# Three passes over halves for six of eight output-projection blocks, and the first value-weight loads issued from ScalarE

## The chip, the cores and the metric

The kernel runs on the 8 cores of one Trainium2 chip. Every core computes 128 of the 1024 token rows of the result, from inputs that hold all the rows it needs; there is no exchange between cores. The metric is the device time of the slowest core in microseconds. All numbers of a trace are from one profiled execution, read on its slowest core (core 0) unless another core is named.

## The reference, cut to what matters

Two transformer blocks in float32 over x of 1024 tokens and 1024 features. The part around the change is the end of the first block:

```python
y_pool = pool_mixer(pool_v, pool_w[l], pool_scale[l]) * jax.nn.silu(pool_gate)
y_sb = stick_breaking_attention(...).reshape(B, S, SB_WIDTH)
y_sb = y_sb * jax.nn.silu(sb_gate)
y_mem = memory_attention(...) * jax.nn.silu(mem_gate)
mixed = jnp.concatenate([y_pool, y_sb, y_mem], axis=-1)
x = x + jnp.einsum('bse,ed->bsd', mixed, w_out[l])        # the first output projection
```

After it come, in the second block, an RMS norm, a projection to 4096 features with a short convolution and gates, its output projection, and a banded attention with its own output projection. The value projection of the first block (`sb_v`) stands at the very start of the kernel.

## The kernel before, in words

Features lie on the 128 partitions, tokens along the free dimension. Weights are cut into blocks of 128 output features, 512 KB each (`wall[b]`, 128 rows of 1024 floats): one block and one bank of PSUM make one output tile. The engines' programs are written out by hand and joined by semaphores.

- **Two ways to multiply.** A plain block multiplies the float32 weights with the float32 activations, one matmul instruction per chunk of 128 input features; the trace shows each as two records. A split block makes three matmuls in the type fp32r: high half of the weights by high half of the activations, high by low, low by high (`project`, L1702 to L1704). The high half is a copy to fp32r by ScalarE (`copy_hi`, recorded at L635), the low half is the difference between the float32 value and the high half (`weight_lo`, recorded at L487 on GpSimd). GpSimd's `weight_lo` reads both of its inputs from SBUF.
- **Blocks and slots.** `B_OUT1` to `B_OUT1 + 7` are the first output projection, `B_CONV` and on the 32 blocks of the next projection. From `B_OUT1` on, blocks lie in six slots of SBUF in turn (`OUT_SLOTS = (2, 3, 0, 1, 4, 5)`); the load of a block is issued by SyncE when the block that was last in its slot has been multiplied. `PLAIN` lists the blocks that are multiplied plain; all eight of `B_OUT1` are in it. `HALVES_TURN` counts the split blocks of a slot, for the semaphores.
- **The stage before the change.** The stick-breaking attention runs as 16 units; TensorE, ScalarE, VectorE and GpSimd do other work beside them (`beside`). GpSimd's last pieces are `gate(7)` (L504) and `attention_gate(3)` (L513), which finish the mixed activations `ybuf` of chunk 5; VectorE's last ones are `memory_out` (L1284) and `pool_out(0)`, `pool_out(1)` (L1252), which finish chunks 6, 7, 0 and 1; ScalarE's last one is `gate_act(7)` (L695).
- **The first output projection.** `out1(c)` (L1931) makes output tile `o{c}` over the eight chunks of `ybuf` in the order `MIX_ORDER = (2, 3, 4, 6, 7, 0, 5, 1)`. TensorE does the first four chunks of blocks 0 to 3 first (`early = 4`), then the rest of these four blocks, then blocks 4 to 7.
- **What follows each output tile.** VectorE adds the residual (L1496), ScalarE writes the high half of the next activations and keeps the sum (L940, L941), VectorE writes the low half (L1498), and ScalarE and VectorE square and sum (L934, L1486, L1489). TensorE's first block of `B_CONV` waits for the low half chunk by chunk (`h1_lo`).
- **The start.** SyncE issues the loads in the order of the code: `vecs`, the first half of the tokens of chunk 0, four loads of 64 KB with chunk 0 of the value weights (`first_weights(0)`, L398), the other half of the tokens, chunk 1 of the value weights, the tokens of chunk 1, and so on. ScalarE and VectorE split what has landed (L771, L766, L775, L1299, L1304), and TensorE multiplies chunk after chunk (L2072), 18 matmuls each, while the loads of later chunks run.

Of the kernel before, what the change touches and what calls it, by code (L numbers as in the profile page):

```python
# [5 lines left out]
F32 = mybir.dt.float32  # L6
F32R = mybir.dt.float32r
U32 = mybir.dt.uint32
ACT = mybir.ActivationFunctionType
ALU = mybir.AluOpType  # L10
# [4 lines left out]
P = 128  # L15
D = 1024
KC = D // P
# [5 lines left out]
W = BAND + CONV_HALO  # L23
# [5 lines left out]
PAIRS = 4  # L29
# [11 lines left out]
B_K, B_Q, B_V = (0, 7, 12, 17), (1, 8, 13, 18), (2, 10, 15, 20)  # L41
B_MEM = 3
# [5 lines left out]
B_OUT1 = 28  # L48
B_CONV = 36
# [10 lines left out]
SPLIT = B_K2  # L60
# [26 lines left out]
    SLOT_LAST[_b] = _same[-1] if _same else None  # L87


PLAIN = B_V + tuple(range(B_MEM, B_MEM + 4)) + tuple(range(B_OUT1, B_OUT1 + KC))  # L90
HALVES_TURN = [sum(SLOT[_a] == SLOT[_b] and _a not in PLAIN for _a in IN_ORDER[:IN_ORDER.index(_b) + 1])
               for _b in range(len(SLOT))]

# [50 lines left out]
    0, 8, 16, 24, 32, 40, 64, 66, 67, 68, 69, 70, 86, 88)  # L144

X_H1_HI, X_H1_LO, X_Y = 0, W, 2 * W
MIX_ORDER = (2, 3, 4, 6, 7, 0, 5, 1)
GATE_ORDER = (2, 3, 4, 6, 7, 5, 0, 1)
GATE_USE = ("sg0", "sg1", "sg2", "mg0", "mg1", "sg3", "pg0", "pg1")
# [43 lines left out]
def build(nc, xT, memT, wall, poolw, consts, vecs, gainq, cnt, win, rope, ropeq, out):  # L193
    ctx = ExitStack()
    with ctx:
# [6 lines left out]
        xh, xl = at("xh", 0, [KC, S], F32R), at("xl", 32, [KC, S], F32R)  # L202
# [3 lines left out]
        values = []  # L206
# [100 lines left out]
        def sig(name):  # L307
            if name not in sems:
                sems[name] = ctx.enter_context(nc.semaphore(name))
            return sems[name]  # L310
# [20 lines left out]
        def ready(eng, use):  # L331

            eng.wait_ge(sig(f"bank_ready{BANK[use]}"), TURN[use])
# [29 lines left out]
        def emptied(eng, use):  # L363

            eng.wait_ge(sig(f"bank_free{BANK[use]}"), TURN[use])

        @block.sync
        def _(sy):
# [22 lines left out]
            def tokens(k, part=slice(0, S)):  # L391
                done = "x_rest" if part.start else f"x_in{k}"
                sy.dma_start(xin[:, k, part], xT[:, k, part]).then_inc(sig(done), 16)

            def first_weights(k):

                for p in range(PAIRS):
                    sy.dma_start(values[2][:, p, k, :], wall[B_V[p]][:, P * k:P * k + P]).then_inc(sig(f"v_first{k}"), 16)  # L398
# [18 lines left out]

            sy.dma_start(vec[:, :], vecs).then_inc(sig("vec_in"), 16)

            tokens(0, slice(0, HALF))  # L420
            first_weights(0)
            tokens(0, slice(HALF, S))
            first_weights(1)
            tokens(1)
# [56 lines left out]
        def _(pool):  # L481
# [140 lines left out]
                    gate(6)  # L622
            gate(7)
            attention_gate(3)
            for b in range(B_CONV, SPLIT):
                weight_lo(b)
            for g in range(4):
                sink_scale(g)
# [2 lines left out]
        def _(sc):  # L631
# [161 lines left out]
            def token_norm(a):  # L793
# [3 lines left out]
                emptied(sc, f"xnorm{a}")  # L797
                sc.activation(rbc[:, cols], rbc[:, cols], ACT.Exp, scale=-0.5).then_inc(sig("r_ready"), 1)

            sc.preload_act_table_set("natural_log_exp_and_others")  # L800
            sc.wait_ge(sig("vec_in"), 16)
            first_tokens_hi(0)
# [123 lines left out]
            output_low(UNITS // 2 - 1)  # L926
            gate_act(7)


            def square(c):  # L930

                sc.wait_ge(sig("h1_lo"), c + 1)
                x1 = bank(f"o{c}", slice(0, W))
                sc.activation(x1, x1, ACT.Square).then_inc(sig("sq1_ready"), 1)  # L934

            sc.preload_act_table_set("natural_log_exp_and_others")
            for c in range(KC):
                x1 = bank(f"o{c}", slice(0, W))
                sc.wait_ge(sig("x1_done"), c + 1)
                sc.activation(xl[:, c, X_H1_HI:X_H1_HI + W], x1, ACT.Copy, scale=vec[:, V_GA + c:V_GA + c + 1])  # L940
                sc.activation(xs[:, c, :], x1, ACT.Copy).then_inc(sig("x1_kept"), 1)  # L941
                if c:
                    square(c - 1)
                if KC <= c + LATE < KC + 4:
                    copy_hi(B_OUT1 + c + LATE)
            square(KC - 1)
# [141 lines left out]
        def _(ve):  # L1088
# [389 lines left out]
            pool_out(0)  # L1478
            pool_out(1)

            ve.wait_ge(sig("xs_in"), 16)
            def square_sum(c):
                ve.wait_ge(sig("sq1_ready"), c + 1)
# [196 lines left out]
        def _(pe):  # L1680
# [232 lines left out]
            def parts(t, hi, lo, width):  # L1913
                return (lambda k: t[:, k, hi:hi + width]), (lambda k: t[:, k, lo:lo + width])

            def out1(c, first=0, last=KC):
                b, use = B_OUT1 + c, f"o{c}"
                s = SLOT[b]
                for n in range(first, last):
                    k = MIX_ORDER[n]  # L1920
                    if n == 0:
                        pe.wait_ge(sig(f"w_in{s}"), 16 * SLOT_TURN[b])
                        open_bank(use)
                    if c == 0:
                        if k < 2:
                            emptied(pe, f"pm{k}")
                        elif k < 2 + PAIRS:
                            pe.wait_ge(sig("y_mixed"), k - 1)
                        else:
                            pe.wait_ge(sig("m_mixed"), k - 5)  # L1930
                    ins = pe.matmul(bank(use, slice(0, W)), wraw[s][:, k, :], ybuf[:, k, :], start=(n == 0),  # L1931
                                    stop=(n == KC - 1))
                if last == KC:
                    filled(ins, use)
# [186 lines left out]
            early = 4  # L2121
# [3 lines left out]
            pool_mix(1)  # L2125
            out1(1, 0, early)
            pe.wait_ge(sig("a_split"), 2 * UNITS)
            out1(2, 0, early)
            pe.wait_ge(sig("y_done"), 2 * PAIRS)
            out1(3, 0, early)  # L2130
            for c in range(4):
                out1(c, early, KC)
            for c in range(4, KC):
                out1(c)

            for c in range(KC):
# [247 lines left out]
```

## Time and profile before

| | us |
|---|---|
| median of 3 runs | 469.18 (468.65 to 470.41) |
| the profiled execution | 470.51 |
| its span on core 0, the slowest | 468.7 |
| spans of the eight cores | 465.6 to 468.7 |
| TensorE busy, core 0 | 453.4 (97%) |
| ScalarE, VectorE, GpSimd busy | 220.5, 212.2, 182.6 |

The profiled execution took 1.8 us more than its span: the span runs from the first to the last instruction of a core. "Busy" is the time covered by records of an engine. TensorE's records overlap, so that its pace is read from the starts of records and not from their durations. "Idle before" names the time an engine stood still ahead of an instruction, and what ended it.

### The profile page before, as it was taken

Reading aid. Unit: us, or ns where it says so; the run is one execution under the profiler, and the core shown is the slowest. Engines: PE = TensorE matmul, PEld = TensorE weight load, DVE = VectorE, ACT = ScalarE, POOL = GpSimd, SP = SyncE. Lnnn points to the kernel's source line nnn. Section 1 sums busy time; section 2 is a strip of 40 time slices with the busy share of each in tenths; the row PEclk is TensorE's granted clock in tenths of the full one; section 3 lists DMA queues with packets and bytes.
Section 4 is the critical chain, followed back from the end, with each engine's and each line's share of the span. In section 5 each row is a group of like instructions: output and inputs, shape, how many; then the busy total and the mean of one; then the engine's idle time right before and its main releaser. Section 6 shows DMA issues by size and latency. Waiting matters only on the chain.

```text
span 468.7 us, 7177 instructions; the slowest of 8 cores (465.6 to 468.7 us)
## 1 busy us (share of the span) xinstructions
PE 453.4 (97%) x2806; PEld 393.3 (84%) x2806; DVE 212.2 (45%) x397; ACT 220.5 (47%) x396; POOL 182.6 (39%) x114
## 2 busy tenths in 40 slices
PE   3799999999999999999999999999999999999997
PEld 2588878877788779778898899999999998788785
DVE  2588354435455467566643344333333221525322
ACT  4673563633425644887322555444444742335600
POOL 0004023303323205587710539988888820011300
PEclk9899999999999999999999999999999999999999
DMA  7990444132013023212743545555555599961001
GB/s 139 236 297 16 134 152 164 50 131 91 0 53 129 0 91 97 92 47 37 233 134 93 197 162 180 180 184 185 186 184 181 184 301 347 349 225 52 1 0 47
DMA packets 22602, 65.13 MB, mean 139 GB/s; under 512 B 3244, under 2 KB 7468, under 8 KB 22568
## 3 DMA queue, kind: packets, MB, share of 16 engines
q1 hardware_dynamic: 22568, 64.67, 43.2%
q8 instruction: 23, 0.38, 0.3%
q14 instruction: 11, 0.09, 0.1%
HBM read 62.04 MB, written 0.52 MB: 133 GB/s over the span
## 4 chain that ended last, share of the span: by engine, by line
PE 91%; DVE 3%; DMA 2%; issue 1%; ACT 1%; SPq 1%; DVEq 0%
PE ps L1702 15%; PE ps L1703 14%; PE ps L1704 14%; PE ps L2170 9%; PE ps L2072 9%; PE ps L1931 6%; PE ps L1730 3%; PE ps L1909 3%; PE ps L1760 3%; PE ps L1746 3%; DMA xin<-in_x 2%; PE ps L2155 1%; PE ps L2239 1%; PE ps L1714 1%; PE ps L1781 1%
## 5 line engine op out<-in xcount | busy, mean ns | idle before, releaser
L487 POOL TENSOR_TENSOR weights_a<-weights_in_a,weights_a 128x1024 fp32r<-128x1024 f32 x44 | 105.1, 2403 | 117.3 <-ACT weights_a L635 117.1
L1703 PE MATMUL ps<-xl,weights_a 128*128 128x258 f32 (+3 forms) x376 | 111.6, 297 | 0.0
L1703 PEld LDWEIGHTS ps<-xl,weights_a 128*128 128x128 f32 x376 | 71.1, 189 | 1.5
L1702 PE MATMUL ps<-xh,weights_a 128*128 128x258 f32 (+3 forms) x200 | 64.2, 321 | 0.0
L1704 PE MATMUL ps<-xh,weights_a 128*128 128x258 f32 (+3 forms) x200 | 61.8, 309 | 0.0
L635 ACT ACTIVATE weights_a<-weights_in_a 128x1024 fp32r<-128x1024 f32 x44 | 46.1, 1054 | 30.8 <-DMA weights_in_a<-in_w 30.8
L1702 PE MATMUL ps<-xl,weights_a 128*128 128x258 f32 (+1 forms) x176 | 50.0, 284 | 0.0
L1704 PE MATMUL ps<-xl,weights_a 128*128 128x258 f32 (+1 forms) x176 | 49.5, 281 | 0.0
L1134 DVE TENSOR_TENSOR split_a<-ps,split_a 128x512 fp32r<-128x512 f32 (+1 forms) x32 | 21.0, 656 | 56.2 <-ACT split_a L654 56.2
L2072 PE MATMUL ps<-weights_a,xh 128*128 128x512 f32 x128 | 35.5, 407 | 10.2 <-ACT weights_a L766 7.4
L1702 PEld LDWEIGHTS ps<-xh,weights_a 128*128 128x128 f32 x200 | 37.6, 188 | 7.1 <-issue 5.6
L1704 PEld LDWEIGHTS ps<-xh,weights_a 128*128 128x128 f32 x200 | 37.6, 188 | 2.1
L2072 PEld LDWEIGHTS ps<-weights_a,xh 128*128 128x128 f32 x128 | 25.0, 197 | 15.9 <-ACT weights_a L766 7.3
L654 ACT ACTIVATE split_a<-ps 128x512 fp32r<-128x512 f32 (+1 forms) x32 | 18.3, 572 | 37.8 <-PE ps L1746 37.5
L487 POOL TENSOR_TENSOR weights_b<-weights_in_b,weights_b 128x1024 fp32r<-128x1024 f32 x14 | 33.6, 2407 | 6.0 <-ACT weights_b L635 6.0
L1704 PEld LDWEIGHTS ps<-xl,weights_a 128*128 128x128 f32 x176 | 33.6, 191 | 0.0
L1702 PEld LDWEIGHTS ps<-xl,weights_a 128*128 128x128 f32 x176 | 33.2, 189 | 0.0
L1703 PE MATMUL ps<-xl,weights_b 128*128 128x256 f32 (+1 forms) x112 | 31.5, 282 | 0.0
L558 POOL TENSOR_TENSOR st<-st,sm 128x1024 f32<-128x1024 f32 x4 | 7.6, 1896 | 57.3 <-DVE sm L1635 57.3
L1702 PE MATMUL ps<-xl,weights_b 128*128 128x256 f32 (+1 forms) x80 | 22.8, 285 | 0.0
L635 ACT ACTIVATE weights_b<-weights_in_b 128x1024 fp32r<-128x1024 f32 x14 | 14.8, 1059 | 16.4 <-DMA weights_in_b<-in_w 16.4
L1704 PE MATMUL ps<-xl,weights_b 128*128 128x256 f32 (+1 forms) x80 | 22.5, 281 | 0.0
(275 smaller groups left out, 940.9 us busy)
## 6 DMA issues: line engine op xcount, KB each, us to landing
weights_in_a<-in_w SPq DMA_DIRECT2D x70, 512.0 KB, 4.5
weights_in_b<-in_w SPq DMA_DIRECT2D x20, 512.0 KB, 4.6
weights_in_c<-in_w SPq DMA_DIRECT2D x8, 512.0 KB, 10.1
xin<-in_x SPq DMA_DIRECT2D x7, 512.0 KB, 11.3
vback<-vtok SPq DMA_DIRECT2D x4, 448.0 KB, 3.5
weights_in_a<-in_w SPq DMA_DIRECT2D x12, 128.0 KB, 9.0
xs<-in_x SPq DMA_DIRECT2D x1, 1032.0 KB, 10.3
weights_in_e<-in_w SPq DMA_DIRECT2D x2, 512.0 KB, 12.5
```

The lines of the kernel that those rows point to most:

```text
L487: pool.tensor_tensor(wlo[s][:, :, :], wraw[s][:, :, :], whf[s][:, :, :], ALU.subtract).then_inc(sig(f"w_lo{s}"), 1)
L635: weight_hi(sc, lambda o, i: sc.activation(o, i, ACT.Copy), b)
L654: sc.activation(split_a[h][:, c0 // P:, 0, :], ps[:, TURN_BANK, c0:].rearrange("p (b q) -> p b q", q=P), ACT.Copy).then_inc(sig("a_hi"), 1)
L1134: ve.tensor_tensor(split_a[h][:, c0 // P:, 1, :], ps[:, TURN_BANK, c0:].rearrange("p (b q) -> p b q", q=P), split_a[h].bitcast(F32)[:, c0 ...
L1702: pe.matmul(dst, whi[s][:, k, :], a, start=(n == 0), stop=False)
L1703: pe.matmul(dst, whi[s][:, k, :], z, start=False, stop=False)
L1704: ins = pe.matmul(dst, wlo[s][:, k, :], a, start=False, stop=(n == KC - 1))
L1730: ins = pe.matmul(ps[:, Z_BANK + h, c0:], qraw[p % 3][own, own_queries(u)], kraw[p % 3][own, first:first + HALF - c0], start=True, stop=ha ...
L1746: ins = pe.transpose(ps[:, TURN_BANK, c:c + P], mq[:, u % 2, h, c:c + P], ident)
L1931: ins = pe.matmul(bank(use, slice(0, W)), wraw[s][:, k, :], ybuf[:, k, :], start=(n == 0), stop=(n == KC - 1))
L2072: return pe.matmul(bank(use), x[:, k, P * j:P * j + P], values[w][:, :, k, :], start=start, stop=stop)
L2170: ins = pe.matmul(bank(use, slice(0, 2 * P)), tokens[:, k, :], raw[s][:, :, k, :], start=(k == 0 and not adds), stop=(k == KC - 1), skip_g ...
```

## The change

`PLAIN` keeps blocks 0 and 1 of the first output projection; blocks 2 to 7 are multiplied as split blocks. For that ScalarE writes the high half of `ybuf` into `xh` (`mixed_hi`) and VectorE the low half (`mixed_lo`), eight chunks of 128x258 each. ScalarE copies the high halves of the six weight blocks; the low half of block 2 is made by VectorE, those of blocks 3 to 7 by GpSimd. Blocks 2 and 3 no longer have a part that TensorE does early. At the start, ScalarE issues the four loads of `first_weights(0)` ahead of its table load, and SyncE does not.

```diff
-PLAIN = B_V + tuple(range(B_MEM, B_MEM + 4)) + tuple(range(B_OUT1, B_OUT1 + KC))
+PLAIN_OUT1 = 2
+PLAIN = B_V + tuple(range(B_MEM, B_MEM + 4)) + tuple(range(B_OUT1, B_OUT1 + PLAIN_OUT1))
...
             tokens(0, slice(0, HALF))
-            first_weights(0)
             tokens(0, slice(HALF, S))
...
-            for b in range(B_CONV, SPLIT):
+            for b in range(B_OUT1 + 3, SPLIT):
                 weight_lo(b)
...
+            for p in range(PAIRS):
+                sc.dma_start(values[2][:, p, 0, :], wall[B_V[p]][:, 0:P]).then_inc(sig("v_first0"), 16)
             sc.preload_act_table_set("natural_log_exp_and_others")
...
+            def mixed_hi(n):
+                k = MIX_ORDER[n]
+                if n == 0:
+                    ready(sc, "A5")
+                    sc.wait_ge(sig("halo_mixed"), 1)
+                if n == 3:
+                    ready(sc, "pm1")
+                if k < 2:
+                    emptied(sc, f"pm{k}")
+                elif k < 2 + PAIRS:
+                    sc.wait_ge(sig("y_mixed"), k - 1)
+                else:
+                    sc.wait_ge(sig("m_mixed"), k - 5)
+                sc.activation(xh[:, k, X_MIX_HI:X_MIX_HI + W], ybuf[:, k, :], ACT.Copy).then_inc(sig("mix_hi"), 1)
+            copy_hi(B_OUT1 + 2)
+            for n in range(3):
+                mixed_hi(n)
+            copy_hi(B_OUT1 + 3)
+            for n in range(3, KC):
+                mixed_hi(n)
+            copy_hi(B_OUT1 + 4)
+            copy_hi(B_OUT1 + 5)
...
+                if c in (1, 2):
+                    copy_hi(B_OUT1 + 5 + c)
...
+            def mixed_lo(n):
+                k = MIX_ORDER[n]
+                ve.wait_ge(sig("mix_hi"), n + 1)
+                ve.tensor_tensor(xh[:, k, X_MIX_LO:X_MIX_LO + W], ybuf[:, k, :],
+                                 xh.bitcast(F32)[:, k, X_MIX_HI:X_MIX_HI + W], ALU.subtract).then_inc(sig("mix_lo"), 1)
+            weight_lo(B_OUT1 + 2)
+            for n in range(KC):
+                mixed_lo(n)
...
+                if c >= PLAIN_OUT1:
+                    project(b, use, *parts(xh, X_MIX_HI, X_MIX_LO, W), first, last,
+                            chunks=("mix_lo", 0) if c == PLAIN_OUT1 else None, order=MIX_ORDER)
+                    return
...
-            out1(2, 0, early)
             pe.wait_ge(sig("y_done"), 2 * PAIRS)
-            out1(3, 0, early)
-            for c in range(4):
+            for c in range(2):
                 out1(c, early, KC)
-            for c in range(4, KC):
+            for c in range(2, KC):
                 out1(c)
```

VectorE at the end of the attention, before (line, operation, written tile, read tiles, shape, semaphores waited for): the last product with the pooling gate is followed at once by the residual addition of output tile 0.

```order
L1284 TENSOR_TENSOR ybuf<-ps,ybuf 64x2
L1252 SCALAR_TENSOR_TENSOR ybuf<-ps,vec,ybuf 128x258 [waits bank_free3,bank_free1,bank_free0,gate_done,bank_ready2]
L1252 SCALAR_TENSOR_TENSOR ybuf<-ps,vec,ybuf 128x258 [waits gate_done,bank_ready3]
L1496 TENSOR_TENSOR ps<-ps,xs 128x258 [waits bank_ready4,xs_in]
L1498 SCALAR_TENSOR_TENSOR xl<-ps,vec,xl 128x258 [waits x1_kept]
L1496 TENSOR_TENSOR ps<-ps,xs 128x258 [waits bank_ready5]
```

VectorE at the same place in the changed kernel (its lines have other numbers there):

```order
L1316 TENSOR_TENSOR ybuf<-ps,ybuf 64x2
L1284 SCALAR_TENSOR_TENSOR ybuf<-ps,vec,ybuf 128x258 [waits bank_free3,bank_free1,bank_free0,gate_done,bank_ready2]
L1284 SCALAR_TENSOR_TENSOR ybuf<-ps,vec,ybuf 128x258 [waits gate_done,bank_ready3]
L1126 TENSOR_TENSOR weights_a<-weights_in_a,weights_a 128x1024 [waits w_hi0]
L1516 TENSOR_TENSOR xh<-ybuf,xh 128x258 [waits mix_hi] x8
L1537 TENSOR_TENSOR ps<-ps,xs 128x258 [waits bank_ready4,xs_in]
L1539 SCALAR_TENSOR_TENSOR xl<-ps,vec,xl 128x258 [waits x1_kept]
```

Nine instructions stand between the pooling product and the first residual addition, and all nine read both inputs from SBUF.

GpSimd at the same place in the changed kernel: `w_hi1`, `w_hi4` and `w_hi5` are ScalarE's copies of blocks 3, 4 and 5, and `w_hi2` and `w_hi3` those of blocks 6 and 7. Before, the row behind L513 was the one of `w_hi0` for `B_CONV`.

```order
L507 TENSOR_TENSOR ybuf<-ybuf,gate_111 128x258 [waits gate_act]
L516 TENSOR_TENSOR ybuf<-ybuf,ysb_87 128x256 [waits gate_done,y_done]
L490 TENSOR_TENSOR weights_a<-weights_in_a,weights_a 128x1024 [waits w_hi1]
L490 TENSOR_TENSOR weights_b<-weights_in_b,weights_b 128x1024 [waits w_hi4]
L490 TENSOR_TENSOR weights_b<-weights_in_b,weights_b 128x1024 [waits w_hi5]
L490 TENSOR_TENSOR weights_a<-weights_in_a,weights_a 128x1024 [waits w_hi2]
L490 TENSOR_TENSOR weights_a<-weights_in_a,weights_a 128x1024 [waits w_hi3]
L490 TENSOR_TENSOR weights_a<-weights_in_a,weights_a 128x1024 [waits w_hi0]
```

Five subtractions of a whole block were put ahead of those of `B_CONV`, and the first three are free to start as soon as ScalarE has copied their blocks.

ScalarE at the same place in the changed kernel; the rows from the second to the eleventh are new there (before, the table load followed the first row at once):

```order
L698 ACTIVATE gate_111<-ybuf 128x258 [waits gate_done,bank_free2]
L638 ACTIVATE weights_a<-weights_in_a 128x1024 [waits w_in0]
L949 ACTIVATE xh<-ybuf 128x258 [waits y_mixed,halo_mixed,bank_ready1]
L949 ACTIVATE xh<-ybuf 128x258 [waits y_mixed] x2
L638 ACTIVATE weights_a<-weights_in_a 128x1024 [waits w_in1]
L949 ACTIVATE xh<-ybuf 128x258 [waits m_mixed,bank_ready3]
L949 ACTIVATE xh<-ybuf 128x258 [waits m_mixed]
L949 ACTIVATE xh<-ybuf 128x258 [waits bank_free2]
L949 ACTIVATE xh<-ybuf 128x258 [waits y_mixed]
L949 ACTIVATE xh<-ybuf 128x258 [waits bank_free3]
L638 ACTIVATE weights_b<-weights_in_b 128x1024 [waits w_in4]
L638 ACTIVATE weights_b<-weights_in_b 128x1024 [waits w_in5]
```

Four block copies and eight copies of `ybuf` were put between the last gate and the table load.

## Rows read from the trace of the kernel before

**Rows 1.** Span and mean granted TensorE clock of three cores.

```profile
core 0: 468.7 us, clock 0.996
core 1: 465.6 us, clock 1.000
core 2: 467.8 us, clock 1.000
```

**Rows 2.** The page: chain that ended last, share of the span by engine.

```profile
PE 91%; DVE 3%; DMA 2%; issue 1%; ACT 1%; SPq 1%; DVEq 0%
```

**Rows 3.** The chain in order of time (start us, us, what).

```profile
245.03 26.12 PE ps L1931 x120
```

**Rows 4.** TensorE in order of time (start us, us): one split block's start, and what follows.

```profile
273.90 0.28 PE L1702 MATMUL ps<-xl,weights_a 128*128 128x258 f32 x1
...
276.81 0.60 PE L1714 MATMUL ps<-ssx,cst 128*128 128x258 f32 x2
```

**Rows 5.** ScalarE, GpSimd and VectorE in order of time, at the attention's end.

```profile
243.18 0.41 ACT L695 ACTIVATE gate<-ybuf 128x258 f32<-128x258 f32 x1
...
244.42 0.64 POOL L513 TENSOR_TENSOR ybuf<-ybuf,ysb 128x256 f32<-128x256 f32 x1
...
245.56 0.88 DVE L1252 SCALAR_TENSOR_TENSOR ybuf<-ps,vec,ybuf 128x258 f32<-128x258 f32 x2 [0.24 <-DVE ybuf L1284]
```

**Rows 6.** Groups of instructions (busy us, mean ns of one, then idle before): low halves.

```profile
L487 POOL TENSOR_TENSOR weights_a<-weights_in_a,weights_a 128x1024 fp32r<-128x1024 f32 x44 | 105.1, 2403 | 117.3 <-ACT weights_a L635 117.1
...
L1294 DVE TENSOR_TENSOR weights_a<-weights_in_a,weights_a 128x1024 fp32r<-128x1024 f32 x3 | 3.7, 1221 | 0.5 <-ACT weights_a L761 0.5
```

**Rows 7.** VectorE on core 0 in order of time, where GpSimd starts splitting.

```profile
36.56 1.28 DVE L1304 SCALAR_TENSOR_TENSOR xl<-xin,vec,xh 128x1024 fp32r<-128x1024 f32 x1
37.76 1.22 DVE L1312 TENSOR_TENSOR acc<-acc,xsq 128x1024 f32<-128x1024 f32 x1
39.01 2.31 DVE L1340 CAST later<-cst 128x128 fp32r<-128x128 f32 x1
41.24 2.44 DVE L1341 CAST behind<-cst 128x128 fp32r<-128x128 f32 x1
```

**Rows 8.** GpSimd's first two subtractions, core 0 (ns min/median/max, starts us).

```profile
L487 POOL TENSOR_TENSOR weights_e<-weights_in_e,weights_e x2: 2393/2735/3077, 38.2 to 41.2; 128x1024 fp32r<-128x1024 f32 x2
```

**Rows 9.** The same instructions on core 1: VectorE in order of time, and GpSimd's two.

```profile
36.12 0.22 DVE L1341 CAST behind<-cst 128x128 fp32r<-128x128 f32 x1
36.26 2.37 DVE L1342 TENSOR_TENSOR h_sel<-cst 32x16 f32<-32x16 f32 x1
...
38.83 0.21 DVE L1345 TENSOR_SCALAR hkey<-cst 128x128 fp32r<-128x128 f32 x1
...
L487 POOL TENSOR_TENSOR weights_e<-weights_in_e,weights_e x2: 2441/2586/2732, 36.2 to 38.6; 128x1024 fp32r<-128x1024 f32 x2
```

**Rows 10.** ScalarE's last weight copy ahead of `B_CONV`, core 0.

```profile
268.82 1.06 ACT L635 ACTIVATE weights_b<-weights_in_b 128x1024 fp32r<-128x1024 f32 x1 [2.43 <-DMA weights_in_b<-in_w]
```

**Rows 11.** SyncE's queue at the start, core 0: the four loads in question.

```profile
1.66 1.85 SPq L398 DMA_DIRECT2D weights_in_a<-in_w  x4
```

**Rows 12.** The chain at the start, core 0: the tokens of chunk 1.

```profile
5.93 8.73 DMA xin<-in_x
```

**Rows 13.** TensorE at the start, core 0 in order of time.

```profile
15.97 1.76 PE L2072 MATMUL ps<-weights_a,xh 128*128 128x512 f32 x6 [2.82 <-ACT xh L775]
17.53 2.77 PE L2072 MATMUL ps<-weights_a,xl 128*128 128x512 f32 x6
20.09 3.19 PE L2072 MATMUL ps<-weights_a,xh 128*128 128x512 f32 x12
```

**Rows 14.** Stretches of 1 us, core 0: busy by engine, granted clock, DMA share, GB/s.

```profile
3.00:4.00 1.00, 0.00 (x0) 0.00 (x0) 0.00 (x0) 0.00 (x0) 0.00 (x0) 1.00 0.47 70
...
18.00:19.00 1.00, 1.00 (x4) 0.81 (x3) 0.46 (x2) 0.79 (x1) 0.00 (x0) 0.50 0.93 176
```

**Rows 15.** TensorE at the start on core 2: the same matmuls of chunk 1.

```profile
15.73 1.62 PE L2072 MATMUL ps<-weights_a,xh 128*128 128x512 f32 x6 [2.30 <-ACT xh L775]
```

More of the change, by code:

```diff
@@ L146 @@
 X_H1_HI, X_H1_LO, X_Y = 0, W, 2 * W
+X_MIX_HI, X_MIX_LO = 0, W
 MIX_ORDER = (2, 3, 4, 6, 7, 0, 5, 1)
```

## Prediction, made blind

> **What bounds the kernel now.** I looked first at the cores: the spans run from 465.6 to 468.7 us and core 0 is the slowest [rows 1]. The chain that ended last is TensorE for 91% of it [rows 2], so an edit counts only by what it does to TensorE's own work or to the few places where TensorE waits. In the chain in order of time the first output projection is one unbroken piece: 120 records in 26.12 us, 0.218 us a record, up to 271.15 [rows 3]. Eight more records stand before it; 128 records are the 64 plain matmuls of eight blocks, so a plain block takes 16 x 0.218 = 3.48 us. TensorE waits for nobody there. The other three engines are nearly free: ScalarE's gate ends at 243.6, GpSimd at 245.1, VectorE at 246.4 [rows 5]. The start is the second place that the change touches: there TensorE stands still for 2.82 us until the tokens of chunk 1 have landed and been split [rows 12, 13].
>
> **What the six blocks save.** A split block of 24 matmuls with 258 columns starts at 273.90, and the next thing at 276.81: 2.91 us [rows 4]. Six blocks save 6 x (3.48 - 2.91) = 3.4 us of TensorE, if nothing makes it wait. That is the whole possible gain of this part.
>
> **When TensorE gets to block 2.** It now does blocks 0 and 1 alone, 24 of the records after 245.03: 24 x 0.218 = 5.2, so they end at 250.25. What they need is there (VectorE's and GpSimd's last pieces, 246.4 and 245.1 [rows 5]), so giving up the early parts of blocks 2 and 3 costs nothing. Without a wait block 2 would end at 250.25 + 2.91 = 253.2, block 7 at 267.7, against 271.15.
>
> **What block 2 needs.** ScalarE's new work starts at 243.5: a block copy is 1.06 us [rows 10] and a 258-column activation 0.41 [rows 5]; back to back each starts about 0.1 before the last has ended, so I take 0.96 and 0.32. The copies of blocks 2, 3, 4 and 5 are done at about 244.5, 246.4, 248.9 and 249.9, and the eight of `ybuf` by 248.0. In time, and so is the table load behind them, as the first residual addition comes later. VectorE starts at 246.36 with the low half of block 2, 1.22 us [rows 6], then the eight `mixed_lo`: a 258-column operation of this engine takes 0.44 (0.88 for two [rows 5]), and VectorE starts the next 0.08 before the end (36.56 + 1.28 against 37.76 [rows 7]), so 0.35 each. Alone that is 1.14 + 8 x 0.35 = 3.9 us, done at 250.3. TensorE would wait for none of it.
>
> **But VectorE is not alone.** GpSimd subtracts blocks 3, 4 and 5 in the same microseconds, 2.40 us each [rows 6]. The trace shows once per core what these two do to each other. On core 0 VectorE's addition with two SBUF inputs runs from 37.76 to 38.98, and GpSimd's first subtraction, started at 38.2, takes 3.08 us where the other took 2.39 [rows 7, 8]: it stood for 0.7 us. The cast behind it, 0.22 us on core 1 [rows 9], takes 2.31 and the next 2.44: each stood behind a subtraction. On core 1 an addition of 32x16 elements, two SBUF inputs again, takes 2.37 us, started just behind a subtraction of GpSimd's [rows 9]. So one of the two stands while the other works, and `weight_lo` and all eight `mixed_lo` are of this kind.
>
> The Trainium skill ("SBUF — State Buffer", section "Who interferes with whom") has this as a rule: a VectorE instruction with two SBUF inputs and a GpSimd instruction that reads SBUF exclude each other for the whole instruction, and the second to issue waits. The trace agrees, with the 2.37 and 3.08 us. The rule speaks against this change; without it the sum would end at the gain of 3.4 us, with it at the hole worked out next.
>
> **Who goes when both want to.** On core 0 GpSimd, which had been waiting, went ahead of the cast at 39.01; then one cast went through between two subtractions, and the second stood for the next one [rows 7, 8]. I take turns: one of GpSimd's, one of VectorE's. VectorE holds from 246.36 to 247.5; GpSimd has block 3 ready since 246.4 and runs to 249.9; `mixed_lo(0)`; block 4 (ready at 248.9); `mixed_lo(1)`; block 5; then `mixed_lo(2)` to `(7)`. There is no fourth subtraction, because ScalarE copies block 6 only after the first residual addition, which stands behind `mixed_lo` on VectorE. Together 1.14 + 3 x 2.40 + 8 x 0.35 = 11.1 us: `mixed_lo(7)` ends at 257.5, whichever side begins. TensorE's block 2 follows it chunk by chunk and ends 0.5 later, at 258.0 instead of 253.2: 4.8 us lost. The net of this part is +4.8 - 3.4 = **+1.4 us**. Behind `mixed_lo` on VectorE stand the residual additions; the first comes at 257.5 instead of 252. Eight rounds at 2 us, with two extra block copies of 1 us, end near 274.5, and the first block of `B_CONV` wants the last low half 2.5 us after 272.6. That just fits, and block 6, copied in the second round at about 260.7, is subtracted by 263.1 and wanted at 266.7. Everything behind moves with TensorE, as each load waits for it.
>
> **TensorE's clock in the hole.** From 250.25 to 255.6 TensorE would work for two groups of 0.36 us only. At the start, after standing still for 2.82 us, core 0 was granted 0.50, the 1.2 GHz level, at 18 to 19 us [rows 14], and its six matmuls of 17.53 took 2.56 us up to the next row, where the six before took 1.56 [rows 13]. Core 2 stood for 2.30 and its mean clock stayed at 1.000 [rows 1, 15]. Two holes of 2.3 with little between lie nearer to the 2.82. The price lies between 0 and 1.5 us (1.0 in that row and some in the next); I take 1.0.
>
> **The start.** SyncE's four issues take 1.85 us and the gap behind them [rows 11], so its later loads can go 1.9 us earlier. But the tokens of chunk 1 were in flight for 8.73 us [rows 12] behind other loads, so the queue's rate decides more than the issue. The engines of the DMA were at 0.47 of their time from 3 to 4 us [rows 14], which the earlier loads would fill. Bounds: 0 and 1.9 us; I take 0.8. ScalarE's first work there waits for landed tokens, so its own four issues, 1.9 us beside SyncE's, cost it nothing. On core 0 the fall of the clock may vanish too, 1.0 us more, but core 2, at 467.8 [rows 1], would then be the slowest, so at most 0.9 of it counts.
>
> **The sum.** Against the profiled execution of 470.5: -0.8 + 1.4 + 1.0 = 472.1, and 471.2 if core 0's fall at the start goes. The median is 1.3 below the profiled execution, which the fall at the start accounts for in part. From the median of 469.2: 469.2 - 0.8 + 1.4 + 1.0 = **470.8 us**. A measurement of this kernel tells about 0.5%, 2.3 us, from no change.
>
> **The rivals.**
> - **VectorE keeps its turn** (25%). If back-to-back VectorE instructions leave GpSimd no opening, the eight `mixed_lo` end at 250.3 and GpSimd's first subtraction at 252.7, just ahead of block 3. For it: on core 1 the second subtraction, started at 38.6, took 2.73 us while VectorE's three operations up to the one at 38.83 ran at their 0.21 [rows 9]. Against it: the casts of core 0, and the addition at 36.26 on core 1 that lost to GpSimd although VectorE had just been at work. Then the gain of 3.4 stays, less a little, as the last load ahead of `B_CONV` (268.8 [rows 10], 4.6 us after block 5 ends at 271.15 - 2 x 3.48 = 264.2) would press on the first conv block: 469.2 - 0.8 - 3.4 = 465.0, up to 465.6.
> - **The clock falls in full, and the start gives nothing** (20%), the side on which it gets slower. TensorE at 1.2 GHz behind the hole costs 1.5, and the loads are bound by rate: 469.2 + 1.4 + 1.5 = 472.1. It decides as soon as the start gives less than 0.6.
> - **The clock holds** (25%): two short holes as core 2's one, 469.2 - 0.8 + 1.4 = 469.8.
> - **The change does nothing at the start** is the lower bound above: 471.6 with the rest as forecast.
>
> **How the numbers follow.** The turns at the port hold about 70% of the chance in three variants, 469.8, 470.8 and 472.1; the kept turn 25%, and 5% are left for something else. The range reaches from the kept turn's 464.8 to 472.4. The turns' own range is 469.3 to 472.4. Faster by over 0.5% (under 466.8) is the kept turn and half of the rest: 0.28. Slower by over 0.5% (over 471.5) is the full fall of the clock and a little: 0.24. The same: 0.48.
>
> **What will show it.** VectorE's eight rows `xh<-ybuf,xh`: one or two of them at 2.4 us and the others at 0.43, or all at 0.43. GpSimd's rows for blocks 3 to 5 packed from 247 on, or first starting after 250. TensorE's idle time ahead of block 2's chunks, 4.8 us or none, and the granted clock between 252 and 262. TensorE's start on chunk 1, 15.97 before. I am wrong if TensorE waits for none of `mix_lo`, or if the pace of 2.91 us a block is not kept with `xh` and `xl` both read from one tile.

## The result, and the profile after

The changed kernel takes 472.19 us (471.68 to 473.07) against 469.03 us (468.37 to 470.41) of the kernel before beside it: ratio 1.0064, 95% interval 1.0050 to 1.0077. It is 0.64% or 3.0 us slower, which is more than the 0.5% that a measurement of this kernel can tell from no change. Its profiled execution took 472.13 us. All times and ratios here leave out the executions of a slower kind (485.9 to 539.0 us), in which cores of one die, at times of both, were granted a lower clock.

Three of the cores after, to be read beside [rows 1]: span and mean granted clock.

```profile
core 0: 468.8 us, clock 0.993
core 1: 470.3 us, clock 0.993
...
core 4: 470.2 us, clock 0.996
```

Core 0, the slowest before, is where it was. Cores 1 and 4, at 465.6 and 466.8 us before, are now the slowest. No core's mean clock is 1.000 any more. The page's chain, by engine and then the line that carries block 2's waits (busy, mean ns | idle before, and who ended it):

```profile
PE 90%; DVE 5%; issue 2%; DMA 1%; ACT 1%; ACTq 0%; DVEq 0%
...
L1743 PE MATMUL ps<-xh,weights_a 128*128 128x258 f32 (+3 forms) x232 | 74.9, 323 | 3.7 <-DVE xh L1516 3.7
```

VectorE has gone from 3% of the chain [rows 2] to 5%, and TensorE has stood for 3.7 us in wait of `mixed_lo` (line 1516). VectorE in order of time on core 1, then its eight pieces with their shortest, median and longest:

```profile
244.25 1.22 DVE L1126 TENSOR_TENSOR weights_a<-weights_in_a,weights_a 128x1024 fp32r<-128x1024 f32 x1
245.38 9.26 DVE L1516 TENSOR_TENSOR xh<-ybuf,xh 128x258 fp32r<-128x258 f32 x8
254.57 0.42 DVE L1537 TENSOR_TENSOR ps<-ps,xs 128x258 f32<-128x258 f32 x1
```

```profile
L1516 DVE TENSOR_TENSOR xh<-ybuf,xh x8: 413/416/2589, 245.4 to 254.2; 128x258 fp32r<-128x258 f32 x8
```

GpSimd on the same core (in brackets how long it had stood, and for whom):

```profile
244.37 3.32 POOL L490 TENSOR_TENSOR weights_a<-weights_in_a,weights_a 128x1024 fp32r<-128x1024 f32 x1 [1.42 <-ACT weights_a L638]
247.65 5.02 POOL L490 TENSOR_TENSOR weights_b<-weights_in_b,weights_b 128x1024 fp32r<-128x1024 f32 x2
258.75 4.78 POOL L490 TENSOR_TENSOR weights_a<-weights_in_a,weights_a 128x1024 fp32r<-128x1024 f32 x2 [6.08 <-ACT weights_a L638]
```

Of the eight pieces, the first three take 2.57 to 2.59 us and the other five 0.41. The eight together take 9.26 us on this core, and between 9.26 and 9.28 on each of the others. GpSimd does three subtractions in the same stretch, and its fourth comes at 258.75, behind the first residual additions. TensorE on core 1: block 2 from 248.12, and the first matmul on `xl`, where `B_CONV` starts, as the last row.

```profile
248.12 0.36 PE L1743 MATMUL ps<-xh,weights_a 128*128 128x258 f32 x1
...
250.52 0.39 PE L1743 MATMUL ps<-xh,weights_a 128*128 128x258 f32 x1 [1.81 <-DVE xh L1516]
...
253.01 0.58 PE L1743 MATMUL ps<-xh,weights_a 128*128 128x258 f32 x1 [1.86 <-DVE xh L1516]
253.39 0.42 PE L1744 MATMUL ps<-xh,weights_a 128*128 128x258 f32 x1
...
258.77 0.42 PE L1745 MATMUL ps<-xh,weights_a 128*128 128x258 f32 x1
258.98 0.35 PE L1743 MATMUL ps<-xh,weights_a 128*128 128x258 f32 x1
...
272.53 0.28 PE L1743 MATMUL ps<-xl,weights_a 128*128 128x258 f32 x1
```

Two holes, 1.81 and 1.86 us, ahead of the second and third chunk. Then, from 253.01 to 258.98, 27 matmuls start 0.215 us apart (the first two 0.38) instead of 0.121 us. The stretches of 3 us on core 1 show why (busy time of TensorE, its weight loads, VectorE, ScalarE, GpSimd; then the granted clock, the DMA share, GB/s):

```profile
250.00:253.00 3.00, 0.63 (x3) 0.42 (x3) 3.00 (x3) 0.00 (x0) 2.67 (x2) 0.88 0.38 153
253.00:256.00 3.00, 2.99 (x14) 2.99 (x15) 2.18 (x7) 0.76 (x2) 0.00 (x0) 0.50 0.00 0
256.00:259.00 3.00, 3.00 (x16) 3.00 (x16) 1.80 (x5) 2.32 (x5) 0.25 (x1) 0.50 0.24 42
259.00:262.00 3.00, 3.00 (x26) 3.00 (x26) 1.25 (x3) 2.96 (x6) 3.00 (x2) 0.98 0.36 138
```

The granted clock is 0.50, the 1.2 GHz level, for some 6 us behind the holes. From block 2's first matmul to `B_CONV` this core takes 272.53 - 248.12 = 24.4 us, where six plain blocks take 6 x 3.48 = 20.9 and six split ones without a hole 17.5. Cores 0 and 6 take 24.2 to 24.4 as well, the other five 23.2.

The start of core 1 after: ScalarE's queue and its first weights, then TensorE's first rows.

```profile
0.74 1.85 ACTq L804 DMA_DIRECT2D weights_in_a<-in_w  x4
...
9.03 0.63 ACT L769 ACTIVATE weights_a<-weights_in_a 128x512 fp32r<-128x512 f32 x1 [2.76 <-DMA weights_in_a<-in_w]
...
9.71 2.93 PE L2117 MATMUL ps<-weights_a,xh 128*128 128x512 f32 x6 [9.71 <-ACT weights_a L769]
12.43 1.99 PE L2117 MATMUL ps<-weights_a,xl 128*128 128x512 f32 x6
14.26 2.88 PE L2117 MATMUL ps<-weights_a,xh 128*128 128x512 f32 x12
```

The weights that ScalarE asked for at 0.74 us are there only at 9.0, and TensorE starts at 9.71. Before the change this core started at 7.27; all eight started between 6.42 and 7.80 before, and between 7.74 and 9.71 after. But nothing interrupts it now: no core stands for chunk 1, where core 0 stood for 2.82 us at 15.97 [rows 13] and core 2 for 2.30 [rows 15].

### The profile page after: what moved, and what is told of

Its sections match the earlier page's. It is cut to its first block, busy times and chain, and to the rows that moved or that the text cites. A ratio compares the mean times of both kernels' runs of the same rounds, so it can differ in the third digit from the quotient of the medians.

```text
span 470.3 us, 7304 instructions; the slowest of 8 cores (467.3 to 470.3 us)
## 1 busy us (share of the span) xinstructions
PE 451.8 (96%) x2854; PEld 394.4 (84%) x2854; DVE 222.6 (47%) x406; ACT 228.7 (49%) x410; POOL 194.4 (41%) x119
## 4 chain that ended last, share of the span: by engine, by line
PE 90%; DVE 5%; issue 2%; DMA 1%; ACT 1%; ACTq 0%; DVEq 0%
PE ps L1743 16%; PE ps L1744 15%; PE ps L1745 15%; PE ps L2117 10%; PE ps L2213 9%; PE ps L1771 3%; PE ps L1950 3%; PE ps L1801 3%; PE ps L1787 3%; PE ps L2198 1%; DMA weights_in_a<-in_w 1%; PE ps L2282 1%; PE ps L1755 1%; DVE xh L1516 1%; PE ps L1822 1%
## 5 line engine op out<-in xcount | busy, mean ns | idle before, releaser
L490 POOL TENSOR_TENSOR weights_a<-weights_in_a,weights_a 128x1024 fp32r<-128x1024 f32 x47 | 112.8, 2417 | 109.1 <-ACT weights_a L638 108.7
L1743 PE MATMUL ps<-xh,weights_a 128*128 128x258 f32 (+3 forms) x232 | 74.9, 323 | 3.7 <-DVE xh L1516 3.7
L1745 PE MATMUL ps<-xh,weights_a 128*128 128x258 f32 (+3 forms) x232 | 72.1, 311 | 0.0
L638 ACT ACTIVATE weights_a<-weights_in_a 128x1024 fp32r<-128x1024 f32 x48 | 50.3, 1054 | 22.8 <-DMA weights_in_a<-in_w 22.7
L1743 PEld LDWEIGHTS ps<-xh,weights_a 128*128 128x128 f32 x232 | 45.1, 194 | 11.5 <-issue 6.0
L1745 PEld LDWEIGHTS ps<-xh,weights_a 128*128 128x128 f32 x232 | 45.0, 194 | 2.1
L490 POOL TENSOR_TENSOR weights_b<-weights_in_b,weights_b 128x1024 fp32r<-128x1024 f32 x16 | 38.4, 2419 | 4.9 <-ACT weights_b L638 4.9
L1743 PE MATMUL ps<-xl,weights_b 128*128 128x256 f32 (+1 forms) x80 | 22.8, 285 | 0.0
L638 ACT ACTIVATE weights_b<-weights_in_b 128x1024 fp32r<-128x1024 f32 x16 | 16.8, 1055 | 11.1 <-DMA weights_in_b<-in_w 11.1
```

What stands on the lines that cost most here:

```text
L490: pool.tensor_tensor(wlo[s][:, :, :], wraw[s][:, :, :], whf[s][:, :, :], ALU.subtract).then_inc(sig(f"w_lo{s}"), 1)
L638: weight_hi(sc, lambda o, i: sc.activation(o, i, ACT.Copy), b)
L1743: pe.matmul(dst, whi[s][:, k, :], a, start=(n == 0), stop=False)
L1745: ins = pe.matmul(dst, wlo[s][:, k, :], a, start=False, stop=(n == KC - 1))
```

## The experiments

In what follows "the stage" is the time from TensorE's first matmul of block 2 to its first on `xl`. Line numbers are those of each kernel.

**Each part alone.** First the projection's part, with the four loads back on SyncE:

```diff
             tokens(0, slice(0, HALF))
+            first_weights(0)
             tokens(0, slice(HALF, S))
...
-            for p in range(PAIRS):
-                sc.dma_start(values[2][:, p, 0, :], wall[B_V[p]][:, 0:P]).then_inc(sig("v_first0"), 16)
```

> The projection's part alone: the loads of the first chunk of value weights are back on SyncE, as before the change. My theory, that VectorE and GpSimd take turns and TensorE's clock falls in the hole: from TensorE's first matmul of block 2 to its first on B_CONV the changed kernel took 22.9 to 24.1 us on its cores where the plain blocks take 20.9, so this kernel is 2.0 to 3.2 us slower than the kernel before, 471.2 to 472.2 us. Rival, that the later landing of the first weights makes the loss and the projection is even: 469.0 us, ratio 1.000.

Measured: ratio 1.0064 (1.0041 to 1.0088), 472.71 us. TensorE on core 0 of this kernel, where the stage begins and ends:

```profile
249.10 0.36 PE L1742 MATMUL ps<-xh,weights_a 128*128 128x258 f32 x1
...
273.25 0.28 PE L1742 MATMUL ps<-xl,weights_a 128*128 128x258 f32 x1
```

24.2 us here, and 23.2 to 24.2 on all cores. The projection's part makes the whole loss, 3.0 us. The kernel before took 469.9 us beside this run and the next three, 0.9 more than beside the changed kernel, so the ratios are what to compare: the time lies above the 472.2 expected at most, and the loss within the 2.0 to 3.2.

Then the start's part: the kernel before, with the four loads on ScalarE (the same lines, the other way round).

> The start's part alone: the kernel before, with ScalarE issuing the loads of the first chunk of value weights. My theory: the core that reaches the projection last does so at 249.0 us where it was 249.9 before, a gain of 0.9 us, so 468.1 us (467.6 to 469.0), while cores 1, 4 and 7 are 1 to 1.7 us later than before. Rival, that the start makes the loss of the whole change: 471 to 472 us.

Measured: ratio 0.9987 (0.9975 to 0.9999), 469.60 us: 0.6 us gained, where 0.9 was expected. TensorE starts at 7.75 to 9.89 us and stands on no core for chunk 1. The rival is out. The two parts sum to 2.4 us and the whole measured 3.0, as much as the projection's part alone (both 1.0064). The intervals allow the sum; whether the start's gain is lost beside the projection's part stays open.

**GpSimd held.** The whole change, with one wait on GpSimd:

```diff
+            pool.wait_ge(sig("mix_lo"), KC)
             for b in range(B_OUT1 + 3, SPLIT):
                 weight_lo(b)
```

> The whole change, but GpSimd waits until all eight mixed_lo are done before its first subtraction for blocks 3 to 7. My theory, that the two engines exclude each other: VectorE's eight pieces take 2.8 us instead of 9.3, TensorE waits for none of them over 0.3 us, the clock stays at 1.00 and blocks 2 to 7 take 17.5 to 18.0 us instead of 22.9 to 24.1. GpSimd's block 3 is done 0.5 us before it is wanted. With the slowest core at 249.0 that is 5.4 us less than the changed kernel: 466.2 us, between 465.4 and 467. Rival, that VectorE is slow by itself or ScalarE's halves come late: 472 us, as the whole change.

Measured: ratio 0.9924 (0.9900 to 0.9949), 466.46 us: 0.76% faster than before the change. On core 1 of this kernel VectorE, GpSimd, and TensorE at both ends of the stage:

```profile
244.62 2.78 DVE L1517 TENSOR_TENSOR xh<-ybuf,xh 128x258 fp32r<-128x258 f32 x8
...
247.49 2.40 POOL L490 TENSOR_TENSOR weights_a<-weights_in_a,weights_a 128x1024 fp32r<-128x1024 f32 x1 [5.30 <-DVE xh L1517]
...
247.04 0.47 PE L1744 MATMUL ps<-xh,weights_a 128*128 128x258 f32 x1
...
264.72 0.28 PE L1744 MATMUL ps<-xl,weights_a 128*128 128x258 f32 x1
```

The same eight pieces take 2.78 us instead of 9.26 when GpSimd does not work beside them, and the stage 17.7 us on every core. The clock stays at 1.00. VectorE's slowness and ScalarE's lateness are out as rivals.

**One turn instead of three.** GpSimd may do block 3 at once and is held after it:

```diff
             for b in range(B_OUT1 + 3, SPLIT):
                 weight_lo(b)
+                if b == B_OUT1 + 3:
+                    pool.wait_ge(sig("mix_lo"), KC)
```

> The whole change, with GpSimd free to do block 3 at once but held after it until the eight mixed_lo are done. Theory, that each of GpSimd's subtractions in the stretch costs VectorE one turn of 2.4 us: with one in place of three the eight mixed_lo take 2.8 + 2.1 to 2.4 = about 5.1 us instead of 2.8 (held) and 9.3 (free). They start 2.4 us ahead of block 2 and end 2.7 us behind its start, so TensorE stands for 0 to 0.5 us only: 466.6 to 467.3 us, clock 1.00. Rival, that any contention at all spoils the stretch: a loss of over 2 us against the held kernel.

Measured: ratio 0.9927 (0.9916 to 0.9939), 466.34 us. VectorE's eight pieces on core 1, and GpSimd's second subtraction, which waits for them:

```profile
L1518 DVE TENSOR_TENSOR xh<-ybuf,xh x8: 415/416/2599, 245.0 to 249.5; 128x258 fp32r<-128x258 f32 x8
```

```profile
250.02 4.75 POOL L490 TENSOR_TENSOR weights_b<-weights_in_b,weights_b 128x1024 fp32r<-128x1024 f32 x2 [2.73 <-DVE xh L1518]
```

The eight take 4.96 us: none, one and three subtractions beside them give 2.78, 4.96 and 9.26 us, so each one costs VectorE 2.2 us. The stage is 17.6 us on every core, as with GpSimd held. One turn fits into the lead that VectorE has over TensorE, three do not.

**The hole filled with unread matmuls.** This leaves the turns as they are and gives TensorE something to do. The result of the added matmuls goes into the bank that block 3 overwrites.

```diff
+                    if chunks and chunks[0] == "mix_lo" and n in (1, 2):
+                        for _ in range(12):
+                            pe.matmul(bank("o3", slice(0, W)), whi[s][:, order[0], :], xh[:, order[0], 0:W], start=True,
+                                      stop=True, skip_group_check=True)
                     if chunks:
                         pe.wait_ge(sig(chunks[0]), chunks[1] + n + 1)
```

> The whole change, with 12 matmuls of 258 columns ahead of the second and of the third chunk of block 2 whose result nobody reads (into the bank that block 3 overwrites), so that TensorE works in the hole. The turns of VectorE and GpSimd stay as they are. My theory, that the fall of TensorE's clock is due to the hole and costs 1.6 to 2.9 us of the whole: the clock stays at 1.00, blocks 2 to 7 take 21.0 to 21.5 us, and the time is 470.2 us (469.5 to 470.8). Rival, that the time is all in the hole itself: no gain, 472.2 us or more.

Measured: ratio 1.0019 (1.0005 to 1.0033), 470.75 us, against 1.0064 of the whole change: 0.45% or 2.1 us come back. TensorE on core 1, and the stretch in which the clock had been 0.50:

```profile
248.34 1.60 PE L1741 MATMUL ps<-xh,weights_a 128*128 128x258 f32 x12
250.35 0.39 PE L1747 MATMUL ps<-xh,weights_a 128*128 128x258 f32 x1 [0.40 <-DVE xh L1516]
...
250.81 1.61 PE L1741 MATMUL ps<-xh,weights_a 128*128 128x258 f32 x12
252.87 0.39 PE L1747 MATMUL ps<-xh,weights_a 128*128 128x258 f32 x1 [0.45 <-DVE xh L1516]
```

```profile
253.00:256.00 3.00, 3.00 (x25) 3.00 (x26) 2.18 (x7) 0.75 (x2) 0.00 (x0) 1.00 0.00 0
```

The useful work waits just as long, but the clock is 1.00 and the stage takes 21.8 us on all eight cores. That is 0.3 us above the 21.5 expected at most. So the hole alone costs 21.8 - 17.7 = 4.1 us, and the clock 23.2 - 21.8 = 1.4 us on five cores of the changed kernel and 24.4 - 21.8 = 2.6 us on core 1 (2.4 and 2.5 on cores 6 and 0).

**One hole at a time.** The same, with the 12 matmuls ahead of the second chunk only (`n == 1`), and then ahead of the third only (`n == 2`).

> The whole change with the 12 unread matmuls only ahead of the second chunk of block 2, so that of the two holes only the second, 1.86 us, is left. Theory, that TensorE's clock falls because two holes lie close together: a single hole leaves it at 1.00, as core 2's hole of 2.30 us at the start did, blocks 2 to 7 take 21.8 us on all cores, and the ratio is that with both holes filled, 1.002. Rival, that one hole of this size is enough: the clock falls after it and the blocks take 23 us or more, ratio 1.005 or more.

> The same with the 12 matmuls only ahead of the third chunk, so that only the first hole, 1.81 us, is left. Theory as for the one before: clock at 1.00, 21.8 us, ratio 1.002. Rival: the fall comes with the first hole already, 23 us or more, ratio 1.005 or more.

Measured: 1.0056 (1.0042 to 1.0070), 472.17 us, and 1.0028 (1.0018 to 1.0038), 470.64 us. The first ratio is the rival's; the interval of the second holds the theory's 1.002 and not the rival's 1.005. In the profiled executions neither holds on every core: with the second hole left, the clock fell on six cores of eight (stages of 23.1 to 23.3 us) and held on two (21.8); with the first left, it fell on four (22.6 to 22.8) and held on four. Cores 2 and 3 of the first of the two kernels, the row behind the same hole, and what came next on core 3:

```profile
253.23 0.39 PE L1747 MATMUL ps<-xh,weights_a 128*128 128x258 f32 x1 [1.87 <-DVE xh L1516]
```

```profile
254.00 0.58 PE L1747 MATMUL ps<-xh,weights_a 128*128 128x258 f32 x1 [1.87 <-DVE xh L1516]
254.38 0.42 PE L1748 MATMUL ps<-xh,weights_a 128*128 128x258 f32 x1
```

The holes are equal to 0.01 us; on core 2 the matmul behind takes 0.39, on core 3 it takes 0.58 and the next 0.42. A hole of 1.87 us is thus one that the clock survives on some cores and not on others. The mean clocks of the other executions say how often (0.996 or less where it fell, 0.999 or more where it held). With the second hole left, it fell on 31 of 48 cores (six executions of eight cores), on at least four in each execution. With the first left, it fell on 17 of 96, and on no core in four executions of twelve. With both, in the changed kernel, it fell on 48 of 48. So the second hole by itself nearly brings the whole loss back, and the first mostly does not. Why they differ, at 1.87 and 1.81 us, stays open. They also differ in the filled stretch that stands ahead of the one and behind the other.

**The start, with GpSimd held.** Three kernels; each has the one wait on GpSimd of above, and so stands against 0.9924. In the first all loads are on SyncE as before the change.

> GpSimd held until the eight mixed_lo are done, and the loads of the first chunk of value weights back on SyncE. Theory, that the start gives what it gave alone, 0.6 us (ratio 0.9987): 467.2 us, between 466.6 and 468, with TensorE starting at 7.1 to 8.2 us and standing 0 to 3.2 us for chunk 1. Rival, that the start's part is worth nothing or a loss once the projection is mended: 466.6 us or less.

Measured: ratio 0.9939 (0.9925 to 0.9953), 466.91 us. TensorE starts at 6.55 to 8.55 us and stands for 0 to 2.6 us. The median is 0.45 us more than with the loads on ScalarE, and the intervals overlap: the expected 0.6 is neither confirmed nor excluded. In the second, ScalarE issues the second chunk's weights instead of the first's:

```diff
-            first_weights(1)
...
+            for p in range(PAIRS):
+                sc.dma_start(values[2][:, p, 1, :], wall[B_V[p]][:, P:2 * P]).then_inc(sig("v_first1"), 16)
```

> GpSimd held, SyncE loads the first chunk of value weights again, and ScalarE issues those of the second chunk instead. Theory, that the order of the bytes decides and not who issues: the second chunk's weights now share the engines of the DMA with the first chunk's, so TensorE starts later than the 7.3 us of before, near 8 to 9 us, and the sum is as with the first chunk's on ScalarE, 466.6 us (466 to 467.2). Rival, that the issues held the tokens of chunk 1 back: TensorE starts at 7.3 us and waits under 1 us for chunk 1 on every core, 465 to 466 us.

Measured: ratio 0.9936 (0.9918 to 0.9954), 466.32 us. TensorE on core 0:

```profile
10.07 2.93 PE L2118 MATMUL ps<-weights_a,xh 128*128 128x512 f32 x6 [10.07 <-ACT weights_a L770]
```

All eight cores start between 9.16 and 10.07 us, although SyncE issues the first chunk's weights as before the change: what ScalarE's queue carries delays them. It was more than the 8 to 9 us that I expected, and the time is still the expected one. In the third, ScalarE issues only the first half of the tokens of chunk 0:

```diff
-            tokens(0, slice(0, HALF))
+            first_weights(0)
...
+            sc.dma_start(xin[:, 0, 0:HALF], xT[:, 0, 0:HALF]).then_inc(sig("x_in0"), 16)
```

> GpSimd held, and ScalarE issues only the first half of the tokens of chunk 0 while SyncE goes straight on with the first chunk's weights, so that what TensorE needs first is in flight first on two queues. Theory, that the bytes ahead of the first matmul decide its start: it comes at 7.0 to 7.5 us, and one issue fewer on SyncE lets chunk 1 land 0.4 us sooner: 466.2 us (465.4 to 467). Rival, that a second queue at the start holds the first one back whatever it carries: start at 8 us or later, 466.6 us or more.

Measured: ratio 0.9935 (0.9917 to 0.9954), 466.96 us. TensorE on core 0, with its wait for chunk 1:

```profile
6.73 3.32 PE L2117 MATMUL ps<-weights_a,xh 128*128 128x512 f32 x6 [6.73 <-ACT weights_a L770]
...
15.47 1.63 PE L2117 MATMUL ps<-weights_a,xh 128*128 128x512 f32 x6 [1.26 <-ACT xh L779]
```

Starts of 5.74 to 7.67 us: a second queue that carried what is needed first did not delay the first matmul. But TensorE then stands for up to 1.7 us in its first 30, and no gain over the other starts can be told. Joined with the one turn of above:

> GpSimd held after its first subtraction (one turn), and at the start ScalarE issues the first half of the tokens of chunk 0 while SyncE goes on with the first chunk's weights. Theory: blocks 2 to 7 in 17.6 us and TensorE's start at 5.7 to 7.7 us with waits of 0 to 1.7 us for chunk 1, which is worth at most a few tenths against the loads on ScalarE: 466.2 us, ratio 0.992 (0.990 to 0.994). Rival, that the earlier start is given back in full by later chunks: ratio 0.9935 as with the tokens alone.

Measured: ratio 0.9941 (0.9922 to 0.9960), 466.86 us. That is nearer to the rival's 0.9935 than to the 0.992 of the theory, which lies just outside the interval; core 2 stood for 3.4 us in its first 30 us.

Four starts with a mended projection lie at 0.9924 to 0.9939, inside each other's intervals. What the start is worth stays open beyond the 0.6 us that it gave alone, with an interval from 0.05 to 1.2. The two best versions are those with ScalarE's loads as in the change and GpSimd held, before or after its first subtraction: 466.5 and 466.3 us, 0.76% and 0.73% less than the kernel before.

## Why the prediction was right or wrong, point by point

It gave 470.8 us, 1.6 above the median of before; the change cost 3.0. The time lies in the range, near its upper end, and on the side, slower by over 0.5%, to which it gave 0.24. That it lies in the range, 0.2 us from its end, owes something to luck: the hole was forecast 0.7 us too dear and the clock 1.1 us too cheap, and 0.6 us of the loss belongs to no term.

- **Six blocks save 3.4 us: right.** Held, the stage takes 17.7 us where the plain blocks take 20.9, 3.2 us less.
- **TensorE reaches block 2 with VectorE ahead of it: right.** VectorE's `weight_lo` starts at 244.25 on core 1, block 2 at 248.12, 3.9 us later as in the sum (246.36 and 250.25).
- **VectorE and GpSimd take turns, three of GpSimd's: right, shown by the 2.78, 4.96 and 9.26 us.** The order was as forecast: TensorE's second and third chunk wait, then the rest comes at once. A turn cost 2.2 us and not the 2.40 of GpSimd's whole subtraction, and the hole 4.1 instead of 4.8 us. The rival that VectorE keeps its turn is out on all eight cores. The Trainium skill ("SBUF — State Buffer", section "Who interferes with whom") states that of a VectorE instruction with two SBUF inputs and a GpSimd instruction that reads SBUF, one blocks fully while the other has the ports, and is not slowed in part. The trace agrees: the three pieces that waited took 2.57 to 2.59 us, and those that did not kept their 0.41 us.
- **The clock's fall costs 1.0 us, between 0 and 1.5: wrong in size; this is the step that failed.** It cost 1.4 us on five cores and 2.4 to 2.6 on three, 2.1 in the time. The forecast took its price from the one fall in the trace [rows 13, 14]: 1.0 us for six matmuls, and "some in the next" row up to 1.5. One more row of TensorE on core 0 of the kernel before, and the two behind it, give the whole price of that fall:

```profile
23.11 1.52 PE L2072 MATMUL ps<-weights_a,xl 128*128 128x512 f32 x6
24.47 2.88 PE L2072 MATMUL ps<-weights_a,xh 128*128 128x512 f32 x12
27.19 1.52 PE L2072 MATMUL ps<-weights_a,xl 128*128 128x512 f32 x6
```

From 17.53 to 23.11 there are 18 matmuls in 5.58 us; the next 18, up to 27.19, take 4.08. So that fall cost 1.5 us, the upper bound, and the 1.0 left a third of it out. The 1.5 holds for five cores behind these holes. On the other three the slow stretch was longer, on core 1 with 27 matmuls at 1.2 GHz, and no fall in the trace before had shown that. Why it was longer there stays open. The rival in which the clock falls in full gave 472.1, which is nearly the time measured, but in part by luck: its price for the clock was also too small, its hole too large, and its start of nothing stands against 0.6 alone.

- **The clock holds (25%): out.** It fell on all eight cores in every execution; only with one of the holes filled did it hold on some.
- **The start gives 0.8 us: near in size (0.6 alone), wrong in how.** I had SyncE's later loads come earlier and took ScalarE's own to cost nothing. SyncE's did come earlier, chunk 1 waits no longer and the fall at 18 us [rows 14] is gone (with the start's part alone all eight mean clocks are 1.000). But TensorE's start came 0.5 to 2.4 us later on every core: on core 1 the four loads of 64 KB took a median of 5.3 us from issue to landing on ScalarE's queue, where SyncE's of that size took 2.9 before. The Trainium skill ("DMA: Bandwidth & Descriptors", section "Issuing engines are not separate DMA queues") says that DMAs of all issuing engines run on the same 16 DMA engines and interleave. The trace agrees: SyncE's other loads of 64 KB took 5.6 us in the same stretch.

So the terms were, against those forecast: hole 4.1 for 4.8, blocks -3.2 for -3.4, clock 2.1 for 1.0, start -0.6 for -0.8. They sum to 2.4 (forecast 1.6), and 3.0 was measured for the whole; where the other 0.6 went is not shown.

## What to carry to other kernels

- Work that is split off to VectorE with both inputs in SBUF is to be counted together with what GpSimd reads from SBUF in the same stretch; one wait on GpSimd, placed where its result is not yet due, turned a loss of 0.64% into a gain of 0.76%.
- A hole in TensorE of about 1.9 us has two prices, itself and the slow stretch that may follow; take the second from the whole of such a stretch, up to the first matmul that is at full pace again, and allow for a longer one. As the slowest of eight cores gives the time, it counts as soon as it comes on several of them; one hole did that in every execution here, the other in some.
- Loads on a second queue do not come on top: what it carries delays the other queue's. Here it gave some 0.6 us: waits of up to 2.8 us for chunk 1 were gone, but the first matmul came 0.5 to 2.4 us later.

## What the runs showed of the hardware that was not expected

- The same hole (1.87 us, the same instructions around it) left the granted clock at 1.00 on two cores and brought it to 0.50 on six; which cores kept theirs changed from one execution to the next. Two such holes with three matmuls between brought it down on all eight cores in all six executions of the changed kernel.
- A piece of VectorE that stood behind a subtraction of GpSimd's took up to 2.59 us where its own work takes 0.41, that is 2.18 of waiting, though the subtraction is 2.40 us long in the held kernel.
- The weights that ScalarE's queue carried delayed SyncE's earlier ones: with the second chunk's there, the first chunk's came at 9.2 to 10.1 us for TensorE instead of the 6.6 to 8.6 with all loads on SyncE.
